# First two input panels of an encoder step computed in token halves, the first half ahead of the rest of x

### What does this kernel compute?

```python
def rmsnorm(x, g):
    xf = x.astype(jnp.float32)
    y = xf * lax.rsqrt(jnp.mean(xf * xf, axis=-1, keepdims=True) + EPS)
    return (y * g.astype(jnp.float32)).astype(x.dtype)
...
    for i in range(DEPTH):
        z = rmsnorm(x, g_mix[i]) @ w_in[i]      # 1024 x 1024, eight panels of 128 columns
        qm = rmsnorm(z[..., MIX_WIDTH - MEM_WIDTH:].reshape(B, L, MEM_HEADS, MEM_HEAD_DIM), q_norm_mem[i])
        ...
        x = x + jnp.concatenate([op, om], axis=-1) @ w_out[i]
        x = x + swiglu(x, g_ffn[i], w_gu[i], w_down[i])
```

### Which lines change?

x is loaded as two tiles of 128 tokens, then the first 32 tokens of the third tile (together 288, the first half), panel 0, the sample tokens, the rest of the third tile, the fourth tile, and panel 1. The gain row gets its own small turn. Panel 0 and then panel 1 are computed on the first half; the three pieces left over are turned between the chunks of panel 0. Then the second half of x is split, and both panels are computed on it. The squares of three pieces, and the turn of the other vectors, move behind the second half's splitting. The two accumulators have one bank for each half, as before.

```diff
-    X_ORDER = (0, TT, 1, 2, 3)
+    HEAD = HALF - 2 * P
+    X_PIECES = ((0, 0, P), (1, 0, P), (2, 0, HEAD), (TT, 0, LS), (2, HEAD, P), (3, 0, P))
+    X_ORDER = (0, 1, TT, 2, 3)
+    assert 0 < HEAD < P and HEAD % 32 == 0
     x_jobs = []
...
-            for n, t in enumerate(X_ORDER):
-                if n == TT - 1:
-                    add("first_panel", sn=0)
-                if n < TT:
-                    add("x_squares", t=t, n=n)
-                x_jobs.append(turn("x", t=t, n=n))
+            def x_piece(n):
+                t, c0, c1 = X_PIECES[n]
+                x_jobs.append(turn("x", t=t, n=n, rows=(c0, c1)))
+
+            for n in range(2):
+                add("x_squares", t=X_ORDER[n], n=n)
+                x_piece(n)
+            turn("x_gains")
+            x_piece(2)
+            add("first_panel", sn=0)
+            for c in range(KC):
+                add("split_early", c=c, m=x_jobs[2])
+                add("early_first", k=c, sn=0, q=0, g=0)
+                if c % 2 and c < 6:
+                    x_piece(3 + c // 2)
+            add("early_first", k=KC, sn=0, q=0, g=0)
+            add("first_panel", sn=1)
+            add("early_second", sn=1, q=1, g=1)
+            for c in range(KC):
+                add("split_x0", c=c, xs=take("xs"), m=x_jobs[-1])
             turn("vectors")
-            for c in range(KC):
-                add("split_x0", c=c, xs=take("xs"))
-            add("first_panel", sn=1)
-            add("x_squares", t=X_ORDER[TT], n=TT)
+            for n in range(2, NT):
+                add("x_squares", t=X_ORDER[n], n=n)
             xsq_of[0] = count["sq"]
             add("query_gains")
...
-            for tt in X_ORDER:
-                if tt == 2:
-                    load(0, next(s for s in steps if s.p == 0 and s.kind == "group").view)
-                if tt == TT:
-                    sp.dma_start(XRS[:], x_sample[0]).then_inc(xin_loaded[TT], 16)
-                else:
-                    sp.dma_start(XR[:, tt], x_prompt[0, tt * P:(tt + 1) * P]).then_inc(xin_loaded[tt], 16)
+            for tt in range(2):
+                sp.dma_start(XR[:, tt], x_prompt[0, tt * P:(tt + 1) * P]).then_inc(xin_loaded[tt], 16)
+            sp.dma_start(XR[0:HEAD, 2], x_prompt[0, 2 * P:HALF]).then_inc(head_loaded, 16)
+            load(0, next(s for s in steps if s.p == 0 and s.kind == "group").view)
+            sp.dma_start(XRS[:], x_sample[0]).then_inc(xin_loaded[TT], 16)
+            sp.dma_start(XR[HEAD:P, 2], x_prompt[0, HALF:3 * P]).then_inc(xin_loaded[2], 16)
+            sp.dma_start(XR[:, 3], x_prompt[0, 3 * P:L]).then_inc(xin_loaded[3], 16)
+            load(1, next(s for s in steps if s.p == 1 and s.kind == "group").view)
             sp.wait_ge(xin_loaded[TT - 1], 16)
             for s in steps:
                 if s.kind == "group":
-                    if s.p:
+                    if s.p >= 2:
                         load(s.p, s.view)
...
                 elif s.kind == "x_squares":
                     act.wait_ge(xin_loaded[s.t], 16)
+                    if s.t == 2:
+                        act.wait_ge(head_loaded, 16)
                     if s.n:
...
                     if s.name == "vectors":
-                        a.activation(VEC[:], ps[:, 0, 0:NVEC], ACT.Copy).then_inc(misc_free, 1)
+                        a.activation(VEC[:, G_MIX + 16:NVEC], ps[:, 0, G_MIX + 16:NVEC], ACT.Copy).then_inc(misc_free, 1)
+                    elif s.name == "x_gains":
+                        a.activation(VEC[:, G_MIX:G_MIX + 16], ps[:, 0, 0:16], ACT.Copy).then_inc(misc_free, 1)
                     elif s.name == "x":
-                        n = P if s.t < TT else LS
-                        src = ps[:, 0].rearrange("p (k t) -> p k t", t=P)[:, :, 0:n]
-                        a.activation(X[:, 0:HK, s.t * P:s.t * P + n], src, ACT.Copy).then_inc(misc_free, 1)
+                        c0_, c1_ = s.rows
+                        src = ps[:, 0].rearrange("p (k t) -> p k t", t=P)[:, :, c0_:c1_]
+                        a.activation(X[:, 0:HK, s.t * P + c0_:s.t * P + c1_], src, ACT.Copy).then_inc(misc_free, 1)
...
+                elif s.kind == "split_early":
+                    act.wait_ge(misc_free, s.m + 1)
+                    if s.c >= HK:
+                        act.wait_ge(x_right, 3)
+                    a.activation(XH[:, s.c, 0:HALF], X[:, s.c, 0:HALF], ACT.Copy, scale=VEC[:, G_MIX + s.c:G_MIX + s.c + 1]).then_inc(early_hi, 1)
                 elif s.kind == "split_x0":
-                    act.wait_ge(misc_free, NT + 1)
-                    act.wait_ge(x_right, NT)
-                    a.activation(XH[:, s.c], X[:, s.c], ACT.Copy, scale=VEC[:, G_MIX + s.c:G_MIX + s.c + 1]).then_inc(xh_ready, 1)
+                    act.wait_ge(misc_free, s.m + 1)
+                    if s.c >= HK:
+                        act.wait_ge(x_right, len(X_PIECES))
+                    a.activation(XH[:, s.c, HALF:T], X[:, s.c, HALF:T], ACT.Copy, scale=VEC[:, G_MIX + s.c:G_MIX + s.c + 1]).then_inc(xh_ready, 1)
...
+                elif s.kind == "split_early":
+                    dve.wait_ge(early_hi, s.c + 1)
+                    split_lo_x(XL[:, s.c, 0:HALF], X[:, s.c, 0:HALF], VEC[:, G_MIX + s.c:G_MIX + s.c + 1], XH[:, s.c, 0:HALF]).then_inc(early_lo, 1)
                 elif s.kind == "split_x0":
                     dve.wait_ge(xh_ready, s.xs + 1)
-                    split_lo_x(XL[:, s.c], X[:, s.c], VEC[:, G_MIX + s.c:G_MIX + s.c + 1], XH[:, s.c]).then_inc(xl_ready, 1)
+                    split_lo_x(XL[:, s.c, HALF:T], X[:, s.c, HALF:T], VEC[:, G_MIX + s.c:G_MIX + s.c + 1], XH[:, s.c, HALF:T]).then_inc(xl_ready, 1)
...
+            def first_terms(s, k, half, hi_split, lo_split):
+
+                terms = []
+                if k == 0:
+                    pe.wait_ge(lo_ready, s.q + 1)
+                if k < KC:
+                    pe.wait_ge(*hi_split)
+                    terms += [(k, WH, XH), (k, WL, XH)]
+                if k:
+                    pe.wait_ge(*lo_split)
+                    terms.append((k - 1, WH, XL))
+                c0_, c1_ = halves(T)[half]
+                for k_, w, m in terms:
+                    ins_ = t.matmul(ACCP[:, s.g % 2, half, 0:HALF], w[:, s.sn % SPLIT_SLOTS, k_], m[:, k_, c0_:c1_],
+                                    start=k_ == 0 and w is WH and m is XH, stop=k_ == KC - 1 and m is XL)
+                return ins_
+
+            def second_terms(s, half, r=None):
+
+                c0_, c1_ = halves(T)[half]
                 for w, ms, ready in ((WH, (XH, XL), hi_ready), (WL, (XH,), lo_ready)):
                     pe.wait_ge(ready, s.q + 1)
                     for k in range(KC):
+                        if r is not None and w is WH and k == HK:
+                            sum_of_squares(r)
                         for m in ms:
+                            ins_ = t.matmul(ACCP[:, s.g % 2, half, 0:HALF], w[:, s.sn % SPLIT_SLOTS, k], m[:, k, c0_:c1_],
+                                            start=w is WH and k == 0 and m is XH, stop=w is WL and k == KC - 1)
+                return ins_
...
-                        first_product(s)
+                        for k in range(KC + 1):
+                            ins_ = first_terms(s, k, 1, (xh_ready, s.xs + k + 1), (xl_ready, s.xs + k))
+                        ins_.then_inc(panel_used, 1)
                         continue
                     if s.which == (0, 1):
-                        second_product(s)
+                        second_terms(s, 1, s.r).then_inc(panel_used, 1)
                         continue
                     product(s, KC, s.ncol, hi, lo, width, r=s.r,
                             ready=[(sem_, s.xs + k + 1) for k in range(KC)] if s.first else None)
+                elif s.kind == "early_first":
+                    first_terms(s, s.k, 0, (early_hi, s.k + 1), (early_lo, s.k))
+                elif s.kind == "early_second":
+                    second_terms(s, 0)
...
-                        pe.wait_ge(vec_loaded, 16 * 4)
+                        pe.wait_ge(vec_loaded, 16 * 3)
                         pe.wait_ge(vectors_loaded, 16 * (len(VECTORS) - 4 + 4))
                         turn_blocks(s.m, [(ps[:, 0, 0:NVEC], VROW[:], NVEC)])
-                        turn_over(22)
+                    elif s.name == "x_gains":
+                        pe.wait_ge(gain_row_loaded, 16)
+                        turn_blocks(s.m, [(ps[:, 0, 0:16], VROW[G_MIX:G_MIX + 16], 16)])
                     elif s.name == "x":
-                        pe.wait_ge(xin_loaded[s.t], 16)
-                        n = P if s.t < TT else LS
-                        src = XR[:, s.t] if s.t < TT else XRS[:]
+                        if s.t == 2:
+                            pe.wait_ge(head_loaded, 16)
+                        if (s.t, s.rows[0]) != (2, 0):
+                            pe.wait_ge(xin_loaded[s.t], 16)
+                        n = s.rows[1] if s.t < TT else LS
```

(20 more changed lines are left out.)

### What does the profiler show before the change?

One profiled execution on the slowest core, in us unless ns is written; L12 is line 12 of the kernel. 1 busy time (PEld: TensorE's weight loads), 2 busy tenths in 40 slices (PEclk: granted clock), 3 DMA queues, 4 the chain that ended last, 5 costly groups with the idle time before them and its releaser, 6 DMA issues.

```text
span 1208.4 us, 22604 instructions
## 1 busy us (share of the span) xinstructions
PE 1199.5 (99%) x8821; PEld 1150.4 (95%) x8821; DVE 975.8 (81%) x1579; ACT 637.6 (53%) x1128; POOL 75.8 (6%) x105
## 2 busy tenths in 40 slices
PE   8999999999999999999999999999999999999998
PEld 8998999999999999999987876899999999999998
DVE  5777558999999999976774776557999999999973
ACT  6657335454555555555772357534555555455543
POOL 2000000001001000102000000000001000100200
PEclk9999999999999999999999999999999999999999
DMA  7343222236325433526334310132135433532623
GB/s 249 109 140 104 71 85 81 69 89 139 102 88 117 117 97 94 130 87 173 128 111 138 108 57 2 36 87 85 56 91 124 120 97 94 130 105 80 135 80 105
DMA packets 195242, 124.08 MB, mean 103 GB/s; under 512 B 6339, under 2 KB 185891, under 8 KB 194880
## 3 DMA queue, kind: packets, MB, share of 16 engines
q1 hardware_dynamic: 183904, 103.30, 29.0%
q0 software_dynamic: 11040, 19.27, 7.5%
q10 hardware_dynamic: 192, 0.06, 0.0%
HBM read 106.70 MB, written 7.94 MB: 95 GB/s over the span
## 4 chain that ended last, share of the span: by engine, by line
PE 95%; DVE 2%; ACT 1%; DMA 1%; issue 1%; SPq 0%; DVEq 0%; ACTq 0%
PE ACCP L1985 28%; PE ACCP L2006 25%; PE MISC L2006 23%; PE ACCP L2142 3%; PE ACCP L2165 3%; PE ACCP L2332 2%; PE ACCP L2307 1%; PE MISC L2024 1%; PE MISC L2271 1%; PE MISC L2280 1%; DMA XR<-in_x_prompt 1%; PE MISC L2030 1%; PE ACCP L2047 1%; PE ACCP L2061 1%; PE MISC L2284 0%
## 5 line engine op out<-in xcount | busy, mean ns | idle before, releaser
L1153 ACT ACTIVATE WH<-RAW 128x1024 fp32r<-128x1024 f32 (+2 forms) x149 | 144.2, 968 | 148.4 <-PE ACCP L1985 93.5
L1171 ACT ACTIVATE EH<-SB 128x1024 fp32r<-128x1024 f32 (+1 forms) x116 | 112.6, 970 | 159.8 <-DVE SB L1535 79.2
L1510 DVE TENSOR_TENSOR WL<-RAW,WH 128x1024 fp32r<-128x1024 f32 (+2 forms) x148 | 165.7, 1120 | 35.9 <-ACT WH L1153 35.1
L1541 DVE TENSOR_TENSOR EL<-SB,EH 128x1024 fp32r<-128x1024 f32 (+1 forms) x116 | 128.7, 1109 | 5.4 <-ACT EH L1171 3.5
L2006 PE MATMUL MISC<-BH,EH 128*128 128x288 f32 x360 | 106.7, 296 | 0.0
L2006 PE MATMUL ACCP<-BH,EH 128*128 128x288 f32 x360 | 106.7, 296 | 0.0
L2006 PE MATMUL MISC<-BL,EH 128*128 128x288 f32 x360 | 106.2, 295 | 0.0
L2006 PE MATMUL ACCP<-BL,EH 128*128 128x288 f32 x360 | 106.2, 295 | 0.0
L2006 PE MATMUL MISC<-BH,EL 128*128 128x288 f32 x360 | 105.9, 294 | 0.0
L2006 PE MATMUL ACCP<-BH,EL 128*128 128x288 f32 x360 | 105.8, 294 | 0.0
L1985 PE MATMUL ACCP<-XH,WH 128*128 128x288 f32 x480 | 104.1, 298 | 0.0
(11 more groups left out here) (405 smaller groups left out, 3417.1 us busy)
## 6 DMA issues: line engine op xcount, KB each, us to landing
RAW<-in_w_gu SPq DMA_DIRECT2D x88, 512.0 KB, 4.1
RAW<-in_w_down SPq DMA_DIRECT2D x48, 384.0 KB, 4.0
RAW<-in_w_in SPq DMA_DIRECT2D x16, 512.0 KB, 3.8
RAW<-in_w_mem_kv SPq DMA_DIRECT2D x16, 512.0 KB, 3.8
RAW<-in_w_out SPq DMA_DIRECT2D x16, 512.0 KB, 3.6
X<-PC POOLq DMA_DIRECT2D x48, 144.0 KB, 2.8
RAW<-in_w_down SPq DMA_DIRECT2D x16, 256.0 KB, 2.9
RAW<-in_w_kv SPq DMA_DIRECT2D x8, 512.0 KB, 3.8
```

The costliest lines, as they stand in the source:

```text
L1153: a.activation(panel_in(WH, w % SPLIT_SLOTS, p), panel_in(RAW, p % RAW_SLOTS, p), ACT.Copy).then_inc(split_ready(w, True)[0], 1)
L1171: a.activation(EH[:, first:first + n, 0:nh], mixtures(s)[:, first:first + n, 0:nh], ACT.Copy).then_inc(block_hi, n)
L1510: v.tensor_tensor(panel_in(WL, w % SPLIT_SLOTS, p), panel_in(RAW, p % RAW_SLOTS, p), panel_in(WH, w % SPLIT_SLOTS, p), ALU.subtract).then_ ...
L1541: v.tensor_tensor(EL[:, first:first + n, 0:nh], mixtures(s)[:, first:first + n, 0:nh], EH[:, first:first + n, 0:nh], ALU.subtract).then_in ...
```

### What were the times without the change?

| what | value |
|---|---|
| time, median of 3 runs | 1209.71 us (1209.44 to 1212.15) |
| the profiled execution's own time | 1210.16 us |
| its span in the profile | 1208.4 us |
| TensorE (PE) busy | 1199.5 us, 99% of the span, 8821 matmuls |
| VectorE (DVE) busy | 975.8 us, 81% |
| ScalarE (ACT) busy | 637.6 us, 53% |
| share of PE in the chain that ended last | 95% |
| granted TensorE clock | 9 (90% or more) in all 40 slices |

### What was expected?

TensorE was taken to bound the kernel nearly everywhere; 11.7 + 14.2 + 2.4 + 3.0 + 0.4 + 0.6 = 32.3 us for the panels' end against 29.3, a little perhaps hidden, gave 1212.3 us, range 1209.8 to 1214.8.

### Did it help?

Run time stayed within half a per cent, up by 0.47%.

| what | before | after |
|---|---|---|
| time, median | 1209.71 us (5 runs) | 1215.08 us (5 runs) |
| ratio, 95% interval | | 1.0047 (1.0035 to 1.0058) |
| profiled execution's own time, its span | 1210.16, 1208.4 us | 1214.95, 1213.1 us |
| first matmul of panel 0 | 15.06 us | 11.80 us |
| both panels done (next turn starts) | 29.27 us | 34.05 us |

The kernel is slower by 5.4 us, clear of the noise. The start came earlier, as the change arranged it; the end of the two panels came later, by 4.8 us, and panel 2 by 5.1. Behind that the two traces have the same waits of TensorE, so the difference was made in the first 37 us. The two profiled executions themselves lie 4.8 us apart, and the traces account for that much; the rest of the 5.4 us is no more than the scatter of the kernel before, whose 19 runs beside the experiments reach from 1209.06 to 1211.12 us.

A forecast was written before the change was run, and what follows sets the result against it.

The forecast's parts named there:

- The start: Before panel 0: weights landed at 9.2 us, then WH 1.05 and WL 1.23; first matmul near 11.7 us, 3.3 earlier.
- The turns of the leftover pieces: Between the panels' matmuls on TensorE: 0.71 us for the sample, up to 1.06 for a tile, 2.4 us added.
- The round trips: Behind each leftover piece's turn: TensorE waits for ScalarE's copy and next split, about 1.0 us three times, 3.0 us.
- the panels' own matmuls: Both panels on TensorE: 14.2 us, taken from the kernel before, where they run without a gap.
- The two last waits: Late in the panels, TensorE waits 0.4 us for panel 1's high part and 0.6 us for the squares' sum.
- The sum: End of the two panels: all terms together give 32.3 us against 29.3 before, 3.0 us later.
- may be hidden: Allowance on the 3.0 us of delay: a little of it may be hidden; forecast time 1212.3 us.
- The way to the other side: Not slower: splits run ahead, round trips cost 0.3 us each, last two waits vanish; panels end 29.2 us, kernel 1209.6.

### Why was the prediction wrong?

The forecast was 1212.3 us, slower by 0.2%, and 1214.8 at most; the kernel took 1215.08 against 1209.71, slower by 0.47% (0.35 to 0.58%). Direction and mechanism were right, the size was not: 2.6 us were forecast and 5.4 came.

**The start.** The weights of panel 0 were put at 9.2 us and the first matmul near 11.7. It began at 11.80 us instead of 15.06, a gain of 3.3 us as forecast, but in part by luck. In the profiled execution the weights landed at 8.5 us, and ScalarE began to split them only at 9.43, because the copy of the turned head piece (9.26 us) stood ahead in its order.

**The turns of the leftover pieces, now between the matmuls.** 2.4 us were forecast; they took 0.71 + 1.04 + 1.04 = 2.8. The sample and two whole tiles come to 2.8 by the rows of the kernel before, so one piece was counted as less than a tile. But the 32 head tokens of the third tile are turned a second time with its piece: the source is `XR[0:n]` with n = 128.

**The round trips.** This was the main cause of the measured outcome. A piece is turned on TensorE, copied by ScalarE, and only after that does ScalarE split the next chunk, for which TensorE waits. Forecast: three waits of 1.0 us. Measured: 0.89, 1.00 and 1.11. With nothing changed but that ScalarE and VectorE split two chunks ahead, these waits vanished and the kernel took 1211.52 us, 3.6 of the 5.4 us less, although 0.7 us came back as a wait for panel 1's high part. That the waits had the forecast size is in part luck: a split of half the tokens was priced at half of a whole one, 0.34 us, and took 0.53, while two of the three copies took 0.38 and 0.49 us instead of the 0.60 of a whole tile.

**The step that failed: what a stop of TensorE costs beside the wait.** The forecast took the panels' own matmuls over from the kernel before, 14.2 us, as if they still ran in one piece, and priced a round trip by its wait alone. Without the turns (2.8), the round trips' waits (3.0) and the wait for the squares' sum (0.7), the 22.25 us of the panels leave 15.8 for the same matmuls, 1.5 more. Most of it lies in panel 0's first half: its 24 matmuls took 4.7 us beside turns and waits, the 24 of its second half 3.3, and panel 0 as a whole 8.0 where it took 6.8 in the kernel before. In the waits view this hardly shows, since the view counts gaps of a tenth or two between matmuls as busy. With the splits two chunks ahead that half became 4.2 us shorter, although the named waits in it were only 3.0; some 0.6 us of that came from the turns, which took 2.2 us to the next product instead of 2.8, since without a stop the end of a turn overlaps the matmul behind it. So a round trip cost more than its wait, and that stood in no term of the sum.

What makes TensorE slow behind a stop stays open. It is not shown to be the pace of the splits: the gap of 0.29 us behind the first chunk of panel 0 stands in the change, and again with the splits ahead and with one square and panel 1's split earlier, though the split for which it would have to wait had ended a microsecond before. What the runs show is that the gaps follow a wait of TensorE, and that they went, but for the one at the start, where the waits went.

**The two last waits.** The wait for panel 1's high part (forecast 0.4 us) shrank to about 0.1 us, as TensorE was itself late by then. The wait for the squares' sum (forecast 0.6 us) was 0.69. It was not a loss that could be mended by asking for the sum later: with the sum put eight matmuls back, the kernel took 1214.96 us, 0.1 us less. The norm's factor then came 0.7 us later, and TensorE waited 0.68 us instead of 0.27 for the copy of the turned history behind it. With the splits ahead, one square back where ScalarE idled, and panel 1's split before the last piece, the waits went for good: 1209.60 us, beside 1209.32 for the kernel before.

**The sum.** 32.3 us were forecast for the end of the panels; it was 34.05. The difference is, but for rounding, 0.1 in the start, 0.4 in the turns, 1.5 in the panels' own matmuls, 0.1 in the sum's wait, and 0.4 the other way for the wait for panel 1's high part (what was left of it is in the 1.5). Panel 2 came 5.1 us later, the panels' end only 4.8, for TensorE waited 0.27 us for the copy of the history. The forecast also took 0.4 us off the 3.0 us that its own sum gave, for what "may be hidden", and the rows gave no cause to expect that.

**The way to the other side** (splits far enough ahead that a round trip costs 0.3 us, and the two last waits gone: panels done at 29.2 us, 1209.6 us) is what the kernel with the splits ahead, one square and panel 1's split earlier came to: panels done at 28.80 us, 1209.60 us. That the two times agree to the tenth is chance. It needed another order of the steps; in the order of the change the copy stands ahead of the splits.

### What carries over to other kernels?

When work that was done ahead is moved between dependent steps, look at the order on each engine it passes through, not only at the one that bounds the kernel: a copy that waits for TensorE, placed before the split for which TensorE waits, makes the two take turns. Let the producer run a step or two ahead of the interruption before counting any earlier start as gain, and price a stop at more than its wait: here three waits of 3.0 us in all went, and the stretch became 4.2 us shorter. And an earlier start is worth only what the work moved behind it leaves over: with the splits ahead, one square and panel 1's split earlier, the panels began 3.1 us sooner and took 2.6 us longer for the turns, and what was left could not be told from zero in the time.

### What did the runs show of the hardware that was not expected?

A split of 288 elements on ScalarE takes 525 ns against 765 for 576: cutting it in two costs 0.2 us of ScalarE for each chunk (two times 0.43 against 0.67 in a row). The granted clock stayed at 1.00, the level of 2.4 GHz, in the stretch of 11.80 to 34.05 us, though TensorE had gaps of about 1 us between short bursts.

After a wait, TensorE did not go on at its steady 0.13 us a matmul: the second matmul came after 0.23 to 0.24 us, and the first of the next chunk after 0.27 to 0.29 us, four times in the change, whether its operand had been ready for a microsecond (12.32 us) or for a quarter of one (15.13 us).

ScalarE's first split behind the panels began at 34.54 us, some 0.4 us after the last matmul that it waits for, while in the kernel before the distance was 0.1 us. The profile calls it issue; with the splits ahead, one square and panel 1's split earlier it was there too (28.88 to 29.28 us). Its cause stays open, and no run was made for it.
